# A GpSimd power for the inverse roots, a limit of four on the weight loads, and three unsplit units in the last slab

### Which function is being tuned?

```python
def layer_norm(x, w, b):
    mu = jnp.mean(xf, axis=-1, keepdims=True)
    var = jnp.mean(jnp.square(xf - mu), axis=-1, keepdims=True)
    y = (xf - mu) * lax.rsqrt(var + EPS)
    return (y * w + b)

h = layer_norm(h, ln_in_w, ln_in_b)
mix, cs, gs = token_mixer(h, ...)       # 10 projections of h, short convolution, gated linear attention, w_o
h = layer_norm(ALPHA * h + mix, ln1_w, ln1_b)
f = jnp.square(jax.nn.relu(h @ w1)) @ w2
h = layer_norm(ALPHA * h + f, ln2_w, ln2_b)
```

### Which lines change?

The inverse roots of all four layer norms become one power with exponent -0.5 on GpSimd; ScalarE's square roots and VectorE's reciprocals and corrections go. The load of a unit also waits until the unit four before it has landed. In the last slab, units 3, 7 and 11 are no longer split, and two of the three sums for its norm come at other units.

```diff
+UNDERWAY = 4
...
-    slab("down", NJ - 1, FB * SU, between={5: over("center", 0), 7: over("center", 1), 10: over("center", 2)})
+    slab("down", NJ - 1, FB * SU, between={5: over("center", 0), 6: over("center", 1), 11: over("center", 2)})
...
+NATIVE_LAST = (3, 7, 11)
...
-    return (kind, j) != ("down", NJ - 1) and i % SU in NATIVE.get((kind, j), NATIVE_LATER.get(kind, ()))
+    if (kind, j) == ("down", NJ - 1):
+        return i in NATIVE_LAST
+    return i % SU in NATIVE.get((kind, j), NATIVE_LATER.get(kind, ()))
...
                 if n >= PLACES:
                     sp.wait_ge(half_done, 2 * (n - PLACES) + 2)
+                if n >= UNDERWAY:
+                    old = n - UNDERWAY
+                    sp.wait_ge(landed[old % PLACES], 16 * (old // PLACES + 1))
...
 # ScalarE, the last norm (the other norms likewise)
-                    act.wait_ge(v_ready, 2)
-                    nc.scalar.activation(red_root[:, 0:TOK], var_own[:, :], ACT.Sqrt).then_inc(rstd_ready, 1)
...
 # VectorE, the last norm (the other norms likewise)
                     ts(var_own[:, :], mean_sq, EPS, None, ALU.add).then_inc(v_ready, 1)
-                    dve.wait_ge(v_ready, 2)
-                    nc.vector.reciprocal(red[:, 0:TOK], var_own[:, :])
...
                     dve.wait_ge(rstd_ready, 3)
-                    nc.vector.reciprocal(twice[:, 0:TOK], red_root[:, 0:TOK])
-                    step(tt(red[:, 0:TOK], red_root[:, 0:TOK], red[:, 0:TOK], ALU.mult))
-                    step(tt(twice[:, 0:TOK], twice[:, 0:TOK], red[:, 0:TOK], ALU.add))
...
+# GpSimd
+                if kind == "norm_own":
+                    pool.wait_ge(inv_ready, 1)
+                    power(red_root[:, :], red[:, :], minus_half[:, 0:1].to_broadcast([P, CONV])).then_inc(rstd_ready, 1)
+                elif kind == "pre_root":
+                    pool.wait_ge(pre_inv_ready, 1)
+                    power(root[:, :], var[:, :], minus_half[:, 0:1].to_broadcast([P, PRE])).then_inc(pre_rstd_ready, 1)
+                elif kind == "stat" and j == 2:
+                    pool.wait_ge(v_ready, 1)
+                    power(rstd[:, :], var_own[:, :], minus_half[:, 0:1].to_broadcast([P, TOK])).then_inc(rstd_ready, 1)
+                elif kind == "norm":
+                    pool.wait_ge(v_ready, 2)
+                    power(red_root[:, 0:TOK], var_own[:, :], minus_half[:, 0:1].to_broadcast([P, TOK])).then_inc(rstd_ready, 1)
```

More of the change, by code:

```diff
@@ L148, in plan @@
     slab("cc", 0, between={0: over("own_parts", 0) + over("pre_var", 2, 3), 1: over("pre_inv", 0) + over("pre_root", 0),
-                           2: over("pre_twice", 0), 3: over("pre_scale", 0)})
+                           3: over("pre_scale", 0)})
     slab("cx", 0, between={0: over("pre_affine", 0) + over("pre_scale", 1), 1: over("pre_split", 0),
@@ L279, in build @@
         var_own = sb("var_own", [P, TOK])
-        warm = sb("warm", [P, 1])
         with ExitStack() as landing:
@@ L503, in build @@
         fade_ready = sem("fade_ready")
-        warm_ready = sem("warm_ready")
         tail_ready = sem("tail_ready")
@@ L894, in _ @@
                 if kind == "norm_own":
-                    act.wait_ge(warm_ready, 1)
-                    nc.scalar.activation(warm[:, :], warm[:, :], ACT.Sqrt)
                     act.wait_ge(dev_ready, 1)
                     nc.scalar.activation(sq_own[:, :, :], x_own[:, :, :], ACT.Square).then_inc(sq_ready, 1)
-                    act.wait_ge(inv_ready, 1)
-                    nc.scalar.activation(red_root[:, :], red[:, :], ACT.Sqrt).then_inc(rstd_ready, 1)
                     for n in range(AHEAD):
@@ L906, in _ @@
                     nc.scalar.activation(sq_pre[:, kts, :], x_pre[:, kts, :], ACT.Square).then_inc(pre_sq_ready, 1)
-                elif kind == "pre_root":
-                    act.wait_ge(pre_inv_ready, 1)
-                    nc.scalar.activation(root[:, :], var[:, :], ACT.Sqrt).then_inc(pre_rstd_ready, 1)
                 elif kind == "pre_affine":
@@ L1043, in _ @@
                         rows_used(act, s - 2)
-                    if of == "wo" and j == 0:
-                        nc.scalar.activation(warm[:, :], minus_half[:, :], ACT.Sqrt, scale=-1.0)
                     if of == "V":
@@ L1099, in _ @@
                                                  bias=par[:, P_L2B + kt:P_L2B + kt + 1]).then_inc(row_act, 1)
-                elif kind == "stat" and j == 2:
-                    act.wait_ge(v_ready, 1)
-                    nc.scalar.activation(red_root[:, 0:TOK], var_own[:, :], ACT.Sqrt).then_inc(rstd_ready, 1)
         @block.vector
@@ L1137, in deviations @@
                         .then_inc(dev_ready, 1)
[L1139 to L1143, removed]
             for item in PLAN:
@@ L1150, in _ @@
                     shape = [P, KT, CONV]
-                    nc.vector.memset(warm[:, :], 1.0).then_inc(warm_ready, 1)
                     dve.wait_ge(own_landed, 16)
@@ L1165, in _ @@
                     dve.wait_ge(var_full, 1)
-                    step(ts(red[:, :], g[1][:, 0:CONV], EPS, None, ALU.add))
+                    ts(red[:, :], g[1][:, 0:CONV], EPS, None, ALU.add).then_inc(inv_ready, 1)
+                    dve.wait_ge(inv_ready, 1)
                     dve.sem_inc(g_free[1], 1)
-                    nc.vector.reciprocal(red[:, :], red[:, :]).then_inc(inv_ready, 1)
                     dve.wait_ge(rstd_ready, 1)
-                    twice_root(twice[:, 0:CONV], red_root[:, :], red[:, :])
-                    step(stt(out=x_own[:, :, :], in0=x_own[:, :, :], scalar=0.5,
-                             in1=twice[:, None, 0:CONV].to_broadcast(shape), op0=ALU.mult, op1=ALU.mult))
+                    step(tt(x_own[:, :, :], x_own[:, :, :], red_root[:, None, :].to_broadcast(shape), ALU.mult))
                     step(tt(x_own[:, :, :], x_own[:, :, :], par[:, P_INB:P_INB + KT].unsqueeze(2).to_broadcast(shape), ALU.add))
@@ L1199, in _ @@
                     dve.wait_ge(pre_var_full, 1)
-                    step(ts(var[:, :], g[1][:, 0:PRE], EPS, None, ALU.add))
+                    ts(var[:, :], g[1][:, 0:PRE], EPS, None, ALU.add).then_inc(pre_inv_ready, 1)
+                    dve.wait_ge(pre_inv_ready, 1)
                     dve.sem_inc(g_free[1], 1)
[L1202 to L1205, removed]
                 elif kind == "pre_scale":
@@ L1209, in _ @@
                     dve.wait_ge(pre_sq_ready, 4)
-                    stt(out=x_pre[:, kts, :], in0=x_pre[:, kts, :], scalar=0.5, in1=twice[:, None, :].to_broadcast([P, 4, PRE]),
-                        op0=ALU.mult, op1=ALU.mult).then_inc(scaled_ready, 1)
+                    tt(x_pre[:, kts, :], x_pre[:, kts, :], root[:, None, :].to_broadcast([P, 4, PRE]), ALU.mult)\
+                        .then_inc(scaled_ready, 1)
                 elif kind == "pre_split":
@@ L1415, in _ @@
                     dve.sem_inc(g_free[1], 1)
-                    step(nc.vector.reciprocal(red[:, 0:TOK], var_own[:, :]))
                 elif kind == "stat" and j == 3:
@@ L1420, in _ @@
                     dve.wait_ge(rstd_ready, 2)
-                    nc.vector.reciprocal(twice[:, 0:TOK], red_root[:, 0:TOK])
-                    step(tt(red[:, 0:TOK], red_root[:, 0:TOK], red[:, 0:TOK], ALU.mult))
-                    step(tt(twice[:, 0:TOK], twice[:, 0:TOK], red[:, 0:TOK], ALU.add))
-                    step(ts(rstd[:, :], twice[:, 0:TOK], 0.5, None, ALU.mult))
                     step(tt(shift[:, :], mean[:, :], rstd[:, :], ALU.mult))
@@ L1468, in _ @@
                     dve.wait_ge(rstd_ready, 3)
-                    nc.vector.reciprocal(twice[:, 0:TOK], red_root[:, 0:TOK])
-                    step(tt(red[:, 0:TOK], red_root[:, 0:TOK], red[:, 0:TOK], ALU.mult))
-                    step(tt(twice[:, 0:TOK], twice[:, 0:TOK], red[:, 0:TOK], ALU.add))
                     def scale(n):
                         kts = slice(ST * n, ST * (n + 1))
-                        stt(out=on[:, kts, :], in0=on[:, kts, :], scalar=0.5, in1=twice[:, None, 0:TOK].to_broadcast(shape),
-                            op0=ALU.mult, op1=ALU.mult).then_inc(row_scaled, 1)
+                        tt(on[:, kts, :], on[:, kts, :], red_root[:, None, 0:TOK].to_broadcast(shape), ALU.mult)\
+                            .then_inc(row_scaled, 1)
                     scale(0)
@@ L1521, in _ @@
                 kind, j, i = item
-                if kind == "conv_state":
+                if kind == "norm_own":
[10 more added lines that the diff above has]
+                    power(red_root[:, 0:TOK], var_own[:, :], minus_half[:, 0:1].to_broadcast([P, TOK])).then_inc(rstd_ready, 1)
+                elif kind == "conv_state":
                     pool.wait_ge(tail_stored, 16)
```

### What does the profiler show before the change?

The page is one execution under the profiler, slowest core; times in us unless marked ns, Lnnn a source line. Parts: engine busy times, 40 slices in busy tenths (PEclk is TensorE's granted clock), DMA queues, the critical chain, the costliest instruction groups (busy, mean ns, idle before and its releaser), DMA issues.

```text
span 917.4 us, 9720 instructions; the slowest of 8 cores (908.9 to 917.4 us)
## 1 busy us (share of the span) xinstructions
PE 806.5 (88%) x3482; PEld 506.9 (55%) x3482; DVE 660.8 (72%) x769; ACT 571.1 (62%) x687; POOL 46.6 (5%) x94
## 2 busy tenths in 40 slices
PE   5898999999999999988878789888899878888875
PEld 4466867788876855445445456454455434344443
DVE  5589488889789778978878768556555556555687
ACT  1488787876777868656677556555555445444564
POOL 2000000000000100100300011110011000000000
PEclk9899999999999999988989989999999999999998
DMA  9999999999999999999999999999999999999990
GB/s 275 345 345 330 318 309 296 338 316 317 304 323 333 345 345 321 332 329 324 326 332 340 343 305 343 343 343 338 341 344 340 333 339 352 331 341 335 341 314 27
DMA packets 42816, 295.78 MB, mean 322 GB/s; under 512 B 4901, under 2 KB 5686, under 8 KB 7824
## 3 DMA queue, kind: packets, MB, share of 16 engines
q1 hardware_dynamic: 41248, 290.24, 94.7%
q0 software_dynamic: 1520, 4.92, 1.5%
HBM read 292.45 MB, written 2.69 MB: 322 GB/s over the span
## 4 chain that ended last, share of the span: by engine, by line
DMA 43%; PE 31%; DVE 13%; ACT 8%; issue 3%; SPq 1%; ACTq 0%; DVEq 0%
DMA raw<-in_w 43%; DVE w_lo L1129 9%; PE dbank L621 9%; PE dbank L622 8%; ACT w_hi L888 5%; PE tbank L740 2%; PE dbank L678 2%; PE dbank L679 2%; PE dbank L680 2%; PE dbank L618 2%; PE g L831 1%; ACT x_pre L913 1%; PE g L810 1%; DVE dec L1225 1%; PE g L829 0%
## 5 line engine op out<-in xcount | busy, mean ns | idle before, releaser
L1129 DVE TENSOR_TENSOR w_lo<-raw,w_hi 128x1024 fp32r<-128x1024 f32 x469 | 550.6, 1221 | 227.3 <-ACT w_hi L888 223.6
L888 ACT ACTIVATE w_hi<-raw 128x1024 fp32r<-128x1024 f32 x469 | 467.4, 1050 | 227.7 <-DMA raw<-in_w 187.2
L621 PE MATMUL dbank<-w_hi,act_s 128*102 128x512 f32 x564 | 244.4, 433 | 14.3 <-DVE w_lo L1129 14.3
L622 PE MATMUL dbank<-w_lo,act_s 128*102 128x512 f32 x564 | 228.5, 405 | 0.0
L621 PE MATMUL dbank<-w_hi,big 128*102 128x512 f32 (+1 forms) x272 | 118.8, 437 | 28.1 <-DVE w_lo L1129 28.0
L621 PEld LDWEIGHTS dbank<-w_hi,act_s 128*102 128x102 f32 x564 | 96.8, 172 | 79.1 <-DVE w_lo L1129 32.8
L622 PEld LDWEIGHTS dbank<-w_lo,act_s 128*102 128x102 f32 x564 | 97.4, 173 | 33.2 <-issue 4.7
L622 PE MATMUL dbank<-w_lo,big 128*102 128x512 f32 (+1 forms) x272 | 109.3, 402 | 0.0
L618 PE MATMUL dbank<-raw,act_s 128*102 128x512 f32 x216 | 98.4, 601 | 1.6 <-DMA raw<-in_w 1.6
L621 PEld LDWEIGHTS dbank<-w_hi,big 128*102 128x102 f32 (+1 forms) x272 | 46.2, 170 | 83.8 <-DVE w_lo L1129 52.1
L618 PEld LDWEIGHTS dbank<-raw,act_s 128*102 128x102 f32 x216 | 37.0, 173 | 49.6 <-issue 46.2
(11 more groups left out here) (262 smaller groups left out, 560.2 us busy)
## 6 DMA issues: line engine op xcount, KB each, us to landing
raw<-in_w SPq DMA_DIRECT2D x271, 1024.0 KB, 18.2
raw<-in_w_vs SPq DMA_DIRECT2D x2, 1024.0 KB, 8.7
z<-in_s POOLq DMA_DIRECT2D x4, 512.0 KB, 10.8
out_gla_s<-z POOLq DMA_DIRECT2D x4, 512.0 KB, 10.2
x_pre<-in_x_pre SPq DMA_DIRECT2D x4, 480.0 KB, 9.0
raw<-in_w SPq DMA_DIRECT2D x2, 512.0 KB, 17.2
x_own<-in_x_own SPq DMA_DIRECT2D x1, 304.0 KB, 2.9
out_y<-on SPq DMA_DIRECT2D x4, 72.0 KB, 1.7
```

The lines of the kernel that those rows point to most:

```text
L621: nc.tensor.matmul(bank[0:n, :], tokens[:, kt, :], hi[:, cols], start=first, stop=False)
L622: ins = nc.tensor.matmul(bank[0:n, :], tokens[:, kt, :], lo[:, cols], start=False, stop=last)
L888: nc.scalar.activation(w_hi[:, p % PARTS, :], raw[:, n % PLACES, half, :], ACT.Copy).then_inc(hi_ready, 1)
L1129: tt(w_lo[:, n % PLACES, half, :], raw[:, n % PLACES, half, :], w_hi[:, p % PARTS, :].bitcast(F32), ALU.subtract)\
```

### What were the times without the change?

| what | before |
|---|---|
| time, median of 3 runs | 916.37 us (916.2 to 917.12) |
| the profiled execution: its time; span of the slowest core | 919.22 us; 917.4 us |
| spans of the 8 cores | 908.9 to 917.4 us |
| busy: TensorE, VectorE, ScalarE, GpSimd | 806.5, 660.8, 571.1, 46.6 us |
| HBM read; mean rate over the span | 292.45 MB; 322 GB/s |
| one VectorE subtraction of a half unit (line 1129) | 1.221 us, 469 of them |
| one ScalarE copy of a half unit (line 888) | 1.050 us, 469 of them |
| TensorE, one 512-column pass: split high, split low, float32 (lines 621, 622, 618) | 0.433, 0.405, 0.601 us |
| GpSimd's power on 36 partitions x 1 element (line 1518) | 0.567 us, 4 of them |
| longest shares of the chain that ended last | DMA 43%, PE 31%, DVE 13%, ACT 8% |

### What was predicted before the run?

The prediction took the stream of weights (DMA) to bound the kernel; 916.4 us less 3 for the limit and last slab, with the powers counted as 0, gave 913.4 us, range 908 to 919.5.

### Faster or slower?

The edit cost 3.5% of the run time.

With the change the kernel takes 948.99 us (median, 947.28 to 952.15) against 916.67 us for the kernel before in the same comparison. The ratio is 1.0352, 95% interval 1.0339 to 1.0366: 32 us more. The profiled execution took 948.09 us, its slowest core (core 2) 946.3 us, and all eight cores 941.0 to 946.3 us.

What follows compares the result with a forecast made beforehand.

Steps and rivals of the forecast that it cites:

- the first norms' power costs nothing: At the first norms: the power lies under loads that keep DMA full, so no time was counted for it.
- the power at the end: Last norm, variance to first scaling (old path 1.9 us): 36 elements take 1 to 3 us, about 1 us either way, counted 0.
- the limit and the last slab: End of the weight stream: earlier landing (1 to 3 us) and less VectorE work overlap, together 3 us off the end.
- the limit holds back engines that run ahead: End of the weight stream: holding back early DMA engines brings the awaited last landing forward by 1 to 3 us.
- The rival that was named: Loads after 400 us: four transfers cover DMA engine differences too poorly, 2% rate loss costs 10 us, 923 us; slower 0.24.

Runs made afterwards that it cites:

- that run: The whole change, but with the old inverse root in the prompt's norm (edited from the changed kernel): ratio 1.0041 to the kernel before, 3.8 us slower.

### Why was the prediction wrong?

**The main cause.** The inverse root of the prompt's norm, as one power over 240 elements in each of 128 partitions, takes 38.6 us on GpSimd, where the old chain of reciprocal, square root and correction had its result within some 8 us among other work (the first scaling began at 53.49 us, EPS was added to the variance at 44.91 us). VectorE stood in its order behind that power, the subtractions that split the weights stood behind VectorE's scaling, TensorE behind a subtraction, and the loads behind the places that TensorE did not free. With this one power added to the kernel before and nothing else of the change, the kernel was 30.9 us slower (ratio 1.0337, 1.0304 to 1.0370). With everything but the powers, it was 2.5 us faster (0.9973, 0.9957 to 0.9989). With the power on half of the elements, the loss was 10.8 us (1.0118, 1.0077 to 1.0159). In the two runs with this power alone, full and half, the loss matched TensorE's one wait for a subtraction, 30.2 and 10.4 us.

**The step that failed: the first norms' power costs nothing, since loads that keep DMA full lie over it.** The prediction dismissed the power of the prompt's norm in that one sentence, with no length for it. The loads kept DMA full only while TensorE freed places, and from 55.9 to 86.0 us it freed none; SyncE waited for it once for 26.9 us. So the queue ran dry: over the first 200 us the transfers ran at 268 GB/s in place of 320, and 52 GB/s x 200 us = 10.4 MB, which at the 339 GB/s of the later stages is 31 us. From 400 us on the kernel is bound by the same transfers (338 GB/s from 700 to 800 us, against 339), so what was not loaded early had to be loaded at the end.

**The term that was mis-sized: the power at the end, "1 to 3 us, counted as 0".** A power of 36 elements took 6.1 us, and the path from variance to scaling went from 1.9 to 6.2 us, 4.3 us on the end. The trace of the kernel before had a warning. A power of one element per partition took 0.567 us, and another operation of two tensors on GpSimd, with 16 elements, 0.226 us. An estimate that puts all of the difference, 0.34 us, on the one element gives 12 us for 36 elements and 82 us for 240. That is too much by a factor of two, as the part of a power that does not grow with the elements turned out to be some 0.4 us, but the prediction had no length for the wide power at all.

**What held: the limit and the last slab, forecast at 3 us off the end.** With four loads under way at most and the three unsplit units of the last slab, and the old roots, the kernel was 2.5 us faster (1.0 to 3.9). In its trace the chain that ended last waited for a load until 878.1 us, and in the kernel before until 899.4 us, so the end hung on a late load no longer. How much is the limit's and how much the unsplit units' was not measured apart, so the thought that the limit holds back engines that run ahead remains an argument.

**The rival that was named, and fell.** The prediction's way to be slower was four transfers starving the queue, at 923 us. From 700 to 800 us a load took 12.3 us from issue to landing instead of 20.1, and the rate stayed, 338 against 339 GB/s. That this doubt pointed the right way, to a slower kernel, was luck: its reason did not occur.

**The sum.** -2.5 us for the limit and the last slab, +6.2 for the three narrow powers (with some 0.9 us that may be the table load of that run, which the change does not have), +30.9 for the wide one make 34.6 us; 32.3 were measured. The parts add within their intervals.

### What carries over to other kernels?

An operation that moves to an engine which is nearly idle is not free: give it a length at its real width, from two points if the profile has them, and follow the in-order queues that wait for it. Ask of each wait how long the work that is ready ahead can cover it; here that was next to nothing: with the roots 10.7 and 30.1 us later than before, the kernel was 10.8 and 30.9 us slower. A bundle of edits is priced edit by edit, as here two that gained 2.5 us together were buried under a third.

### What did the runs show of the hardware?

GpSimd's power goes by the elements in a partition: 0.57 us for 1 (on 36 partitions; the others on 128), 6.12 us for 36, 6.46 for 38, 19.5 for 120 and 38.6 for 240. A line through 36 and 240 has 0.159 us an element and 0.4 us to begin with, and it meets the point at 120 (19.5 us). The Trainium skill, "GPSIMD Engine Reference", section 3.1 (Elementwise), has an add of 2048 elements at 4497 ns, by division an estimate of 2.2 ns an element. The power took some 70 times that, so the add's price does not carry over to it. The Trainium skill, "GPSIMD Engine Reference", section 4.1 (Engine selection), gives elementwise additions, multiplications and maxima to VectorE, with GpSimd about two times slower for two inputs. The trace agrees in the direction: a multiplication of 144 elements took GpSimd 0.43 us, and one on VectorE 0.30 us. Of the old root, VectorE's reciprocal of the same 240 columns took 1.65 us.

The long wait also cost TensorE's clock. From 60 to 80 us, where it did nothing, the granted clock was 0.51, the lower level of 1.2 GHz; the first matmul passes after the hole (86.03 us on) started some 0.43 us apart where they had started 0.23 us apart before it; from 93.99 us on they were 0.23 us apart again, and what this cost was not measured apart. The Trainium skill, "Advanced Engine Details and Errata", section Clock Domains, gives 1.2 GHz for an idle TensorE. The trace agrees with its 0.51. The run with the half power had 0.74 in the same 20 us.
